# PEER feed-forward in a Hymba layer: the U block's turn in one group of eight transposes instead of two of four

**Trace summary.** The page is one execution under the profiler, slowest core; times in us unless marked ns, Lnnn a source line. Parts: engine busy times, 40 slices in busy tenths (PEclk is TensorE's granted clock), DMA queues, the critical chain, the costliest instruction groups (busy, mean ns, idle before and its releaser), DMA issues.

```text
span 1563.7 us, 23267 instructions
## 1 busy us (share of the span) xinstructions
PE 1512.8 (97%) x8404; PEld 1281.7 (82%) x8404; DVE 1401.7 (90%) x2988; ACT 596.5 (38%) x968; POOL 493.3 (32%) x422
## 2 busy tenths in 40 slices
PE   7999999899999999999999999999999999999996
PEld 5455654788899999999898999999999899787885
DVE  5887987799999999995999999999999999989997
ACT  3104431521555445543333333333333333334343
POOL 1000000232010411010555565555555555343330
PEclk9999999999999999999999999999999999999998
DMA  9864232230465788789999999999999999999993
GB/s 325 287 217 148 101 138 59 81 98 38 136 212 154 261 262 256 251 278 313 408 396 396 402 401 410 407 397 398 399 407 404 385 402 375 362 406 377 398 391 121
DMA packets 180570, 455.71 MB, mean 291 GB/s; under 512 B 15020, under 2 KB 81700, under 8 KB 178280
## 3 DMA queue, kind: packets, MB, share of 16 engines
q1 hardware_dynamic: 113600, 231.84, 41.2%
q0 software_dynamic: 57632, 209.78, 34.9%
q10 hardware_dynamic: 9224, 12.62, 2.4%
HBM read 421.63 MB, written 32.25 MB: 290 GB/s over the span
## 4 chain that ended last, share of the span: by engine, by line
PE 55%; DVE 13%; DMA 4%; issue 2%; ACT 1%; DVEq 0%; SPq 0%; POOL 0%; ACTq 0%; POOLq 0%
PE peer_psum L1656 13%; PE peer_psum L1660 7%; PE peer_psum L1716 6%; PE peer_psum L1723 6%; PE peer_psum L1731 6%; PE peer_psum L1668 4%; PE peer_psum L1703 3%; PE peer_psum L1720 3%; PE peer_psum L1726 3%; DVE s_all L1807 2%; DMA s_all<-in_peer_v 2%; PE peer_psum L1641 1%; DVE s_all L1902 1%; DVE s_in L1906 1%; DVE s_all L1904 1%
## 5 line engine op out<-in xcount | busy, mean ns | idle before, releaser
L1656 PE MATMUL peer_psum<-hH,hi_slots 128*128 128x320 f32 x1024 | 307.3, 314 | 5.1 <-ACT hi_slots L1599 2.1
L1656 PE MATMUL peer_psum<-hL,hi_slots 128*128 128x320 f32 x1024 | 302.0, 309 | 0.0
L1527 POOL DMA_INDIRECT hT<-in_peer_u,eidx x128 | 146.6, 1145 | 292.0 <-DVE dots L1798 251.5
L1563 ACT ACTIVATE hi_slots<-s_all 128x1024 fp32r<-128x1024 f32 x128 | 135.9, 1062 | 189.2 <-PE peer_psum L1731 172.0
L1527 POOL DMA_INDIRECT hT<-in_peer_v,eidx x128 | 149.6, 1169 | 177.6 <-DVE s_all L1807 164.7
L1656 PEld LDWEIGHTS peer_psum<-hH,hi_slots 128*128 128x128 f32 x1024 | 192.6, 188 | 9.7 <-issue 5.2
L1656 PEld LDWEIGHTS peer_psum<-hL,hi_slots 128*128 128x128 f32 x1024 | 192.6, 188 | 3.1 <-issue 0.2
L1660 PE MATMUL peer_psum<-hH,lo_slots 128*128 128x320 f32 x1024 | 171.2, 309 | 2.1 <-DVE lo_slots L1845 2.1
L1935 DVE TENSOR_TENSOR lo_slots<-s_all,hi_slots 128x1024 fp32r<-128x1024 f32 x128 | 156.3, 1221 | 17.5 <-ACT hi_slots L1563 15.9
L1807 DVE SCALAR_TENSOR_TENSOR s_all<-hT,coef,s_all 128x1024 f32<-128x1024 f32 x126 | 161.3, 1280 | 3.3 <-DMA hT<-in_peer_v,eidx 2.9
L1660 PEld LDWEIGHTS peer_psum<-hH,lo_slots 128*128 128x128 f32 x1024 | 156.6, 188 | 5.1 <-DVE lo_slots L1845 2.6
(11 more groups left out here) (318 smaller groups left out, 2856.6 us busy)
## 6 DMA issues: line engine op xcount, KB each, us to landing
ring<-in_peer_u SPq DMA_DIRECT2D x128, 512.0 KB
s_all<-in_peer_v SPq DMA_DIRECT2D x128, 512.0 KB
gate_table<-lot SPq DMA_DIRECT2D x16, 1280.0 KB, 7.1
lot<-gate_table SPq DMA_DIRECT2D x16, 1280.0 KB
gelu_table<-s_all ACTq DMA_DIRECT2D x56, 160.0 KB
s_in<-gelu_table SPq DMA_DIRECT2D x56, 160.0 KB
x_sb<-in_w_mod POOLq DMA_DIRECT2D x8, 1024.0 KB, 8.2
lot<-in_peer_wq SPq DMA_DIRECT2D x8, 1024.0 KB, 5.6
```

The lines of the kernel that those rows point to most:

```text
L1527: pool.indirect_dma_start(rows_of(j), None, A[table][0], bass.IndirectOffsetOnAxis(eidx[:, k:k + 1], 0)).then_inc(rows_in[j % RG], 16)
L1563: func(H[:, slot_of(w), :], vb[:, w % RING, :], ACT.Copy).then_inc(v_hi, 1)
L1656: mm(ps[:, bank, 0:TD], H[:, b, c * P:(c + 1) * P], h[:, c, T0:T], start=(c == 0 and h is hH), stop=False)
```

**Starting point.**

| what | before |
|---|---|
| time, median of 3 (lowest to highest) | 1563.1 us (1562.98 to 1564.54) |
| span of the profiled execution | 1563.7 us |
| busy share of the span: PE / DVE / ACT / POOL | 97% / 90% / 38% / 32% |
| PE busy, 1000 to 1200 us | 200.00 of 200 us |
| DVE busy, 1000 to 1200 us | 192.25 of 200 us |
| DMA, 1000 to 1200 us | share 1.02, 401 GB/s |
| transposes of a fused turn (L1703) | 576, first at 741.2 us, last at 1319.4 us |
| subtraction of 512 columns, L1949 / L1968 | 689 / 685 ns |
| copy of 512 columns, L1589 / L1599 | 601 / 575 ns |

**Computes.**

```python
def block(ht):
    ...
    cand = (v1[..., :, None] + v2[..., None, :]).reshape(T, PEER_HEADS, PEER_TOPK * PEER_TOPK)
    ...
    top, pos = lax.top_k(cand, PEER_TOPK)
    eidx = jnp.take_along_axis(cidx, pos, axis=-1)
    gate = jax.nn.softmax(top, axis=-1)
    ug = u[eidx]
    act = jax.nn.gelu(jnp.einsum('thkd,td->thk', ug, ht).astype(jnp.float32), approximate=False) * gate
    vg = v[eidx]
    return jnp.einsum('thk,thkd->td', act.astype(ht.dtype), vg)
```

**Patch.** The two groups of four transposes around the first four value products become one group of eight behind them. It fills both banks, and one copy and one subtraction of 1,024 columns take the place of two of 512 each. The scores wait for the whole copy and the whole subtraction, where the high products waited for both copies and the first subtraction, and the low ones for the second. The transposes of a group of four columns start and stop their bank's accumulation once, not each, as in the lead. `value` is cut into three parts in the same order.

```diff
@@ -1408,6 +1408,7 @@
         ps = ctx.enter_context(nc.psum_tensor("peer_psum", [P, 8, 512], F32))
         uT_of = lambda b: ps[:, 2 * b:2 * b + 2, :].rearrange("p a n -> p (a n)")
         y_bank = lambda g, h: ps[:, 2 * g + h, :]
+        turned = ps[:, 6:8, :].rearrange("p a n -> p (a n)")
 
         rows_in, s_stored, g_stored, g_in = sems("rows_in", RG), sems("s_stored", 2), sems("g_stored", 2), sems("g_in", 2)
         u_in, v_in, s_loaded, out_done = keep["u_in"], sems("v_in", RING), sems("s_loaded", RING), sems("out_done", NT)
...
@@ -1584,9 +1585,9 @@
                 if LEAD < n <= NBLK:
                     gelu(n - 1, 6 + (n - 1) % 2)
                 if n < NBLK:
-                    act.wait_ge(half_turned, n - LEAD + 1)
+                    act.wait_ge(u_turned, n + 1)
                     act.wait_ge(u_done, n)
-                    func(H[:, 0, 0:512], ps[:, 6 + n % 2, :], ACT.Copy).then_inc(ua_high, 1)
+                    func(H[:, 0, :], turned, ACT.Copy).then_inc(both_high, 1)
                 if 0 <= w < NBLK and n >= NBLK:
                     value_high(w)
                 if 0 <= w < NBLK:
@@ -1594,9 +1595,6 @@
                     if w >= 2:
                         act.wait_ge(v_done, w - 1)
                     func(aHL[:, w % 2, :, 0], a[:, w % 2, :], ACT.Copy).then_inc(a_hi, 1)
-                if n < NBLK:
-                    act.wait_ge(u_turned, n + 1)
-                    func(H[:, 0, 512:D], ps[:, 7 - n % 2, :], ACT.Copy).then_inc(ub_high, 1)
                 if 0 <= w < NBLK and n < NBLK:
                     value_high(w)
                 for i, last in enumerate((K, K + KB)):
@@ -1698,10 +1696,11 @@
                     if it == SEL_AT[t]:
                         turn_choice(t)
 
-            def turn(n, half):
-                for c in range(4):
-                    last = tr(ps[:, 6 + (n + half) % 2, c * P:(c + 1) * P], ub[:, n % RING, (4 * half + c) * P:(4 * half + c + 1) * P], ident[:])
-                last.then_inc((half_turned, u_turned)[half], 1)
+            def turn(n):
+                for c in range(DC):
+                    last = mm(turned[:, c * P:(c + 1) * P], ub[:, n % RING, c * P:(c + 1) * P], ident[:], is_transpose=True,
+                              start=(c % 4 == 0), stop=(c % 4 == 3), skip_group_check=True)
+                last.then_inc(u_turned, 1)
 
             def value(w, part):
 
@@ -1714,13 +1713,14 @@
                     for g in range(2):
                         for h in range(2):
                             mm(y_bank(g, h), aH[:, NB + g * P:NB + (g + 1) * P], H[:, s, h * 512:(h + 1) * 512], start=first, stop=False)
-                else:
+                elif part == 1:
                     pe.wait_ge(a_lo, w + 1)
                     for h in range(2):
                         mm(y_bank(2, h), both, H[:, s, h * 512:(h + 1) * 512], start=first, stop=False)
                     for g in range(2):
                         for h in range(2):
                             mm(y_bank(g, h), aL[:, NB + g * P:NB + (g + 1) * P], H[:, s, h * 512:(h + 1) * 512], start=False, stop=False)
+                else:
                     pe.wait_ge(v_lo, w + 1)
                     for h in range(2):
                         last = mm(y_bank(2, h), both, L[:, s, h * 512:(h + 1) * 512], start=False, stop=final)
@@ -1736,23 +1736,21 @@
                 w = n - LEAD - 2
                 if w == 0:
                     pe.wait_ge(s_ready, LEAD)
-                if n < NBLK:
-                    pe.wait_ge(u_in[n % RING], 16 * (n // RING + 1))
-                    turn(n, 0)
                 if w >= 0:
                     value(w, 0)
                 if n < NBLK:
+                    pe.wait_ge(u_in[n % RING], 16 * (n // RING + 1))
                     if n > LEAD:
                         pe.wait_ge(s_ready, n)
-                    turn(n, 1)
+                    turn(n)
                 if w >= 0:
                     value(w, 1)
+                if w >= 0:
+                    value(w, 2)
                 if n < NBLK:
-                    pe.wait_ge(ua_high, n - LEAD + 1)
-                    pe.wait_ge(ub_high, n - LEAD + 1)
-                    pe.wait_ge(ua_low, n - LEAD + 1)
+                    pe.wait_ge(both_high, n - LEAD + 1)
+                    pe.wait_ge(both_low, n - LEAD + 1)
                     scores_high(6 + n % 2, 0)
-                    pe.wait_ge(ub_low, n - LEAD + 1)
                     scores_low(6 + n % 2, 0)
             pe.wait_ge(row_done, NROWS)
             for h in range(2):
@@ -1944,9 +1942,6 @@
             for n in range(LEAD, END):
                 w = n - LEAD - 1
                 left = ROWS_AT[n]
-                if n < NBLK:
-                    dve.wait_ge(ua_high, n - LEAD + 1)
-                    v.tensor_tensor(L[:, 0, 0:512], ps[:, 6 + n % 2, :], H[:, 0, 0:512].bitcast(F32), ALU.subtract).then_inc(ua_low, 1)
                 if 0 <= w < NBLK:
                     if w < NF:
                         dve.wait_ge(s_ready, LEAD + w + 1)
@@ -1964,8 +1959,8 @@
                     if left > 3:
                         take_row()
                         left -= 1
-                    dve.wait_ge(ub_high, n - LEAD + 1)
-                    v.tensor_tensor(L[:, 0, 512:D], ps[:, 7 - n % 2, :], H[:, 0, 512:D].bitcast(F32), ALU.subtract).then_inc(ub_low, 1)
+                    dve.wait_ge(both_high, n - LEAD + 1)
+                    v.tensor_tensor(L[:, 0, :], turned, H[:, 0, :].bitcast(F32), ALU.subtract).then_inc(both_low, 1)
                     if left > 1:
                         take_row()
                         left -= 1
```

More of the change, by code:

```diff
@@ L1418, in peer_block @@
              "coef_ready"))
-        (u_turned, half_turned, u_high, u_less, u_low, u_low_dve, ua_high, ua_low, ub_high, ub_low, u_done, s_ready, v_hi, v_lo, v_done, c_done,
+        (u_turned, u_high, u_less, u_low, u_low_dve, both_high, both_low, u_done, s_ready, v_hi, v_lo, v_done, c_done,
          a_ready, a_hi, a_lo, yc_done, folded, y_sq, out_ready) = (sem(n) for n in (
-             "u_turned", "half_turned", "u_high", "u_less", "u_low", "u_low_dve", "ua_high", "ua_low", "ub_high", "ub_low", "u_done", "s_ready",
+             "u_turned", "u_high", "u_less", "u_low", "u_low_dve", "both_high", "both_low", "u_done", "s_ready",
              "v_hi", "v_lo", "v_done", "c_done", "a_ready", "a_hi", "a_lo", "yc_done", "folded", "y_sq", "out_ready"))
```

**Predicted.** TensorE was taken to set the pace of the fused turns, 8.13 us each. Saving 2 us, losing 3 to unevenness and 3 in the first two turns gave +4 us, so 1567 us, range 1560 to 1576.

**After the run.** Slower: a run takes 0.63% more time than it did.

The changed kernel took 1574.0 us (median of 6, 1570.8 to 1577.1) against 1563.8 us before (median of 6 with the earlier three): ratio 1.0063, 95% interval 1.0046 to 1.0080. It is slower by about 10 us, 0.6%.

The account below looks back on a forecast made before the run.

Parts of the forecast that it names:

- bad case: In fused turns, VectorE with 7.7 us of work in 8.13 comes late to the subtraction: stall 0.15 us a turn, about 1575 us.
- One group of transposes gives little: On TensorE, eight transposes in one group save about 0.03 us a turn, some 2 us over 72 turns.
- The first two turns lose about 3 us: In the first two fused turns no value product covers the chain: about 1.6 us lost in each, 3 us.
- tie with the scores' first load: In a fused turn the subtraction was to end at 1012.0, the scores to load their first weights at 1012.05.
- The slack: Before the change, the parts that the first scores need were said to have over 2 us to spare.
- A tie costs 0.04 us a turn by unevenness: In the fused turns, the tie before the scores was to lose about 0.04 us a turn, 3 us.

**Why the prediction was right, and which term was too small.**

It forecast a slower kernel, 1567 us with 1560 to 1576, and 1574.0 us was measured, 10.2 us more than before where about 4 us were forecast. The mechanism was right, but two of its three terms were mis-sized, and the range held only because it reached as far as the bad case that the prediction named.

- **One group of transposes gives little (forecast: 2 us saved in all).** Right. An ordinary fused turn went from 8.13 to 8.11 us, 1.4 us over 69 turns. The engine's work is the same, and two groups of four had cost hardly more than one of eight. The 11.7 us less of copying on ScalarE and the shorter subtractions on VectorE did not show in the turn.
- **The first two turns lose about 3 us, having no value products to cover the chain.** Right in place and sign, but sized at 3 us where 1.8 came. From the last scores of the lead to those of the third fused turn it took 24.66 us in place of 21.41 in the profiled pair. But 1.5 us of that is a fall of the granted clock (0.76 in the mean from 755 to 762 us, against 1.00) that the old order shows too: in the kernel before with only its gate-table loads cut, this stretch took 22.87 us and the clock fell as well. What goes with the change is 1.8 us: TensorE stood idle 5.6 us there, against 3.6 in that run.
- **The chain of eight transposes, copy and subtraction ends in a tie with the scores' first load.** Right. In an ordinary turn the subtraction ends at 1010.29 and the load starts at 1010.40, and as the load starts 0.11 to 0.12 us behind the subtraction in all 72 turns, that gap is the handover and no room is left. The slack that this was set against, over 2 us for what the first scores need, was misread: it holds for VectorE's first subtraction (2.4 us), but the first scores also needed ScalarE's second copy, and that ended only 1.0 us ahead of their load (1011.03 against 1012.05).
- **A tie costs 0.04 us a turn by unevenness, 3 us.** This is the term that failed. Six turns were stretched by 10.0 us in all, where before four had been stretched by 2.2: 7.8 us more. And it isn't spread over the turns: 63 of 69 stayed at about 8.11 us, and the six grew by 1.4 to 2.25 us each. The prediction named VectorE late to the subtraction as its bad case, at 0.15 us a turn and 1575 us; the mean (10.0 us over 69 turns) and the time came out like that, but it took this for less likely than it was, and its reason, 7.7 us of work in a turn of 8.13, is not what did it: nearly all turns had that work and were not stretched. Rows that landed late did it. The cue was in the trace of before, where VectorE waited 8.9 us for late rows in that stretch and TensorE lost 2.2 us by it, as there was 1.0 us of room.

The main cause of the measured loss, 7.8 of some 10 us, is that lost room. VectorE also works on rows of U and V that are gathered from memory for other tokens, and in the trace it takes its work in order: where three rows landed 1.8 us late in all, the subtraction started at 1026.91 though its copy had ended at 1025.26, and the turn grew by 1.5 us. Before, a late VectorE reached the scores through the second copy, with 1.0 us to spare: rows 2.0 us late lengthened a turn by 1.1, and the rest was made up over the next turns. In the changed kernel VectorE has only the 0.35 us for which it otherwise waits for the copy. From 755 to 1335 us TensorE's loads for the scores waited 11.0 us in place of 2.9, while VectorE waited for late rows nearly as long as before, 10.5 us in place of 8.9. Two runs show it from both sides. With only the copy and the subtraction put back into halves, the eight transposes still in one group, the first subtraction ends 1.06 us ahead of the scores' load, and the kernel took 1566.2 us (ratio to before 1.0006, 0.9992 to 1.0020), though its rows were late by 11.2 us. With the changed kernel left as it is, but each load of a table of gate factors (1280 KB, one for eight turns) cut into four, the rows were late by 5.3 us and it took 1563.35 us (0.9985, 0.9969 to 1.0000).

The late rows come for the most part from those loads: cutting them took VectorE's waits for rows from 10.5 to 5.3 us in the changed kernel, and from 8.9 to 0.4 us in the kernel before. All six stretched turns begin 12.7 us after such a load and end 22 to 23 us after it; two of the eight loads passed without harm. The rows are fetched from GpSimd's queue and the tables from SyncE's. The Trainium skill, "DMA: Bandwidth & Descriptors", section "Issuing engines are not separate DMA queues", says that transfers started by different engines run on the same 16 DMA engines and interleave; the trace agrees, with a DMA share of 1.01 to 1.02 from 800 to 1200 us and the rows late behind a load from the other queue.

What stays open: with the loads cut in both kernels the changed one is slower by 3 us, in the profiled pair 1.8 of them at the start of the fused stretch and 1.1 in the 69 turns; why rows still land late there was not followed. Nor was it tried whether the old order of transposes with one long subtraction alone would cost the same.

**What to carry to other kernels.**

Before two small steps of a chain are fused into one, ask when the consumer needs the first half: the fusion saves a fixed cost on engines that may not matter and takes away the room that hid another engine's lateness. Read that room for everything that the consumer waits for, not for one input alone; the smallest counts. A tie on the critical path isn't worth zero; price it by the waits that the old trace shows on the engine that must be on time, the largest of them first. And try large periodic transfers cut up, where a stream that must be on time runs beside them: here that paid in both kernels.

**What the runs showed of the hardware that was not expected.**

- The same 1280 KB in four pieces two turns apart made even the kernel before 4.4 us faster (0.9966, 0.9955 to 0.9978). Its fused turns gained 2.0 us; where the rest came from is not shown.
- Moving one 1.2 us operation from ahead of a subtraction to behind it cost the changed kernel another 9 to 10 us (1584.6 us). The next subtraction behind the rows, V's low part, then came 1.2 us later, and TensorE's loads waited 7.5 us for it; VectorE's waits for rows grew as well, from 10.5 to 17.7 us.
- TensorE's granted clock fell to its lower level for part of 745 to 762 us in five of six profiled executions, in one of them with idle stretches of 1.5 and 2.1 us around it, and stayed at 1.00 in one, with 1.6 and 2.1 us. The fall cost about 1.5 us, as the two executions with the old order show (22.87 against 21.41 us), and the length of the idle stretches does not tell the two cases apart. So a difference of 1 or 2 us between single profiles can be the clock alone.
